# Stores at the end of SyncE's queue, a ring of ten weight chunks, and key/value weights in four chunks

**Profile.** How to read it: one execution, slowest core, us unless ns; L and a number is a source line. 1 busy time by engine, 2 the same in 40 slices (tenths; PEclk the granted TensorE clock), 3 DMA queues, 4 the chain that set the end, 5 groups by cost and what they waited for, 6 DMA issues and landing times.

```text
span 828.1 us, 12144 instructions; the slowest of 8 cores (817.4 to 828.1 us)
## 1 busy us (share of the span) xinstructions
PE 712.3 (86%) x3178; PEld 436.8 (53%) x3178; DVE 660.6 (80%) x683; ACT 564.9 (68%) x630; POOL 89.4 (11%) x85
## 2 busy tenths in 40 slices
PE   3688999998998999798889989889977787787786
PEld 1344766654665788464455545545534333353575
DVE  2669798888778999999787777778877777887876
ACT  4578686776776778477666666668756666676664
POOL 1001004000000131300000101117121000000000
PEclk9979699997898999799999999999999999999998
DMA  8999999999899899999999999999999999999993
GB/s 271 316 350 346 337 336 327 342 346 344 276 303 344 281 335 343 345 339 332 343 344 339 331 341 347 337 330 343 342 316 334 336 347 341 339 337 340 343 331 134
DMA packets 39181, 271.31 MB, mean 328 GB/s; under 512 B 4481, under 2 KB 5025, under 8 KB 6998
## 3 DMA queue, kind: packets, MB, share of 16 engines
q1 hardware_dynamic: 38168, 267.70, 95.6%
q0 software_dynamic: 480, 2.35, 0.8%
q10 hardware_dynamic: 472, 0.51, 0.3%
HBM read 268.98 MB, written 1.55 MB: 327 GB/s over the span
## 4 chain that ended last, share of the span: by engine, by line
PE 40%; DMA 36%; DVE 9%; ACT 6%; issue 6%; POOL 2%; SPq 1%; DVEq 0%; ACTq 0%; POOLq 0%
PE ps L1226 39%; DMA raw<-in_w_stream 34%; DVE w_low L827 7%; ACT w_high L573 5%; POOL v_by_sequence L517 2%; DMA raw<-in_kv_w 2%; PE ps L1337 1%; SPq L372 0%; ACT x_all_T L607 0%; SPq L382 0%; POOL merged L494 0%; DVE x_T L1072 0%; DVE z_c L1045 0%; ACT L676 0%; PE ps L1415 0%
## 5 line engine op out<-in xcount | busy, mean ns | idle before, releaser
L827 DVE TENSOR_TENSOR w_low<-raw,w_high 128x1024 fp32r<-128x1024 f32 x499 | 603.7, 1248 | 145.2 <-ACT w_high L573 140.1
L573 ACT ACTIVATE w_high<-raw 128x1024 fp32r<-128x1024 f32 x497 | 501.7, 1050 | 206.0 <-DMA raw<-in_w_stream 111.6
L1226 PE MATMUL ps<-w_high,x_own_high_low 128*84 128x512 f32 x544 | 194.7, 441 | 20.6 <-ACT w_high L573 19.3
L1226 PE MATMUL ps<-w_low,x_own_high_low 128*84 128x512 f32 x544 | 185.1, 423 | 22.2 <-DVE w_low L827 20.9
L1226 PEld LDWEIGHTS ps<-w_low,x_own_high_low 128*84 128x84 f32 x544 | 80.9, 162 | 95.7 <-issue 69.9
L1226 PEld LDWEIGHTS ps<-w_high,x_own_high_low 128*84 128x84 f32 x544 | 80.4, 162 | 74.2 <-issue 51.5
L1226 PE MATMUL ps<-w_low,u_high_low 128*84 128x512 f32 (+1 forms) x320 | 87.1, 369 | 31.9 <-DVE w_low L827 31.4
L1226 PE MATMUL ps<-w_high,u_high_low 128*84 128x512 f32 (+1 forms) x320 | 85.4, 364 | 5.5 <-ACT w_high L573 5.2
L1226 PEld LDWEIGHTS ps<-w_low,u_high_low 128*84 128x84 f32 x320 | 41.6, 153 | 72.7 <-issue 70.7
L1226 PEld LDWEIGHTS ps<-consts,strip_rows 84*128 84x128 f32 (+1 forms) x544 | 70.1, 202 | 4.8 <-issue 1.0
L1226 PE MATMUL ps<-consts,strip_rows 84*128 84x42 f32 (+1 forms) x544 | 68.1, 288 | 0.2 <-ACT strip_rows L590 0.2
(11 more groups left out here) (263 smaller groups left out, 442.0 us busy)
## 6 DMA issues: line engine op xcount, KB each, us to landing
raw<-in_w_stream SPq DMA_DIRECT2D x245, 1024.0 KB, 16.7
raw<-in_kv_w SPq DMA_DIRECT2D x8, 384.0 KB, 13.3
raw<-in_w_stream SPq DMA_DIRECT2D x6, 512.0 KB, 18.8
x_tok<-in_x_all SPq DMA_DIRECT2D x2, 1024.0 KB, 25.2
C_state<-in_c_state POOLq DMA_DIRECT2D x1, 1032.0 KB, 12.7
c_sample_out<-C_state POOLq DMA_DIRECT2D x1, 1032.0 KB, 13.1
raw<-in_c_own SPq DMA_DIRECT2D x1, 1024.0 KB, 9.0
x_tok<-in_x_all SPq DMA_DIRECT2D x1, 640.0 KB, 33.4
```

Of the source, the lines that this page charges most:

```text
L573: a.activation(wh[:, g % WR], raw[:, n % RING, g % CHUNK], ACT.Copy).then_inc(high_done, 1)
L827: v.tensor_tensor(wl[:, n % RING, g % CHUNK, c], raw[:, n % RING, g % CHUNK, c], wh[:, g % WR, c].bitcast(F32), ALU.subtract).then_inc(low ...
L1226: return nc.tensor.matmul(out, lhsT, rhs, start=start, stop=stop, skip_group_check=True)
```

**Old kernel.**

- median of 3 runs: 831.17 us (825.59 to 845.28)
- profiled execution: 829.91 us
- its span, slowest core: 828.1 us (cores 817.4 to 828.1)
- busy: PE, DVE, ACT, POOL: 712.3, 660.6, 564.9, 89.4 us
- DMA read and written: 268.98 MB, 1.55 MB; 327 GB/s over the span
- chain that ended last: PE 40%, DMA 36%, DVE 9%, ACT 6%

**Reference program.**

```python
z = rmsnorm(x, g_mix) @ w_in + b_in                  # 2048 -> 11272
zq, zk, zv, zi, zf, zo, zu, zc, zb, zga, zgb = split(z)
h, (C_new, n_new, m_new) = mlstm(zq, zk, zv, zi, log_sigmoid(zf))   # chunkwise, state C (256 x 256 per head)
conv_out, conv_state = conv(zc * zu)                 # width 3; the last two rows are an output (z_last)
merged = sigmoid(zga) * ((sigmoid(zo) * h) @ p_a) + sigmoid(zgb) * ((zb * conv_out) @ p_b)
x = x + merged @ w_o
u = relu(rmsnorm(x, g_ffn) @ w_up)                   # 2048 -> 8192
x = x + (u * u) @ w_down
y = rmsnorm(x, g_final)                              # outputs: y, C_new, n_new, m_new, z_last
```

**Modification.** The stores of the states, z_last and m move from GpSimd's queue to the end of SyncE's, behind the last weight transfer and ahead of the store of y. The ring has ten slots. The weights of keys and values come in four chunks of 768 KB (6 KB for a partition) in place of eight of 384 KB; a chunk is used over ten steps, one product every three steps, in place of two neighbouring steps. Room for the slots comes from tiles that share addresses: the prompt's state lies where `q_T` was, and key weights and probabilities where `q_high_low` was, so GpSimd clears the probabilities only when the last k strip is folded. The buffer for GpSimd's transfers shrinks to 4,096 bytes.

```diff
-NKV = 8
+NKV = 4
-KV_EVERY = 12
-KV_AT = [START[ID["up0"]] + KV_EVERY * c for c in range(NKV)]
-KV_END = KV_AT[-1] + KVK - 1
+KV_EVERY = 24
+KV_STEPS = [START[ID["up0"]] + KV_EVERY * (k // KVK) + 3 * (k % KVK) for k in range(KD)]
+KV_AT = KV_STEPS[::KVK]
+KV_END = KV_STEPS[-1]
...
-RING = 8
+RING = 10
...
+        with ExitStack() as gen:
+            cpo = tile("C_prompt", [P, DB, DH + 1], stack=gen)
         qT = tile("q_T", [P, SB, NT])
-        q_hl = tile("q_high_low", [P, SB, M2], F32R)
+        with ExitStack() as gen:
+            q_hl = tile("q_high_low", [P, SB, M2], F32R, stack=gen)
+        Dp = tile("key_weights", [P, TP])
+        Pp = tile("probs", [P, T])
...
                 if n >= RING:
-                    old, o = CHUNKS[n - RING]
-                    if old == "w":
-                        sp.wait_ge(step_used, CHUNK * (o + 1))
+                    old, o, used = CHUNKS[n - RING]
+                    if old != "kv":
+                        sp.wait_ge(step_used, o + used)
                     else:
                         sp.wait_ge(native_used, o + 1)
...
+            sp.wait_ge(s_cnew, len(CR))
+            sp.dma_start(cs_out, cst[:]).then_inc(s_outC, 16)
+            sp.dma_start(cp_out, cpo[:]).then_inc(s_outC, 16)
+            sp.wait_ge(s_zl, 2)
+            sp.dma_start(z_out, zlast[:]).then_inc(s_out, 16)
+            sp.wait_ge(s_row, 1)
+            sp.dma_start(m_out, mo5[:]).then_inc(s_out, 16)
             for s, (k0, k1) in enumerate(Y_PARTS):
                 sp.wait_ge(s_yo, s + 1)
                 sp.dma_start(y_out[:, k0:k1], xg[:, k0:k1]).then_inc(s_outy, 16)
...
-            pool.wait_ge(s_zl, 2)
-            pool.dma_start(z_out, zlast[:]).then_inc(s_out, 16)
...
+            pool.wait_ge(folded, ID["k31"] + 1)
+            g.memset(Pp[:], 0.0).then_inc(s_pz, 1)
...
-            pool.wait_ge(s_row, 1)
-            pool.dma_start(m_out, mo5[:]).then_inc(s_out, 16)
...
-                if s == STORED_AFTER:
-                    pool.wait_ge(s_cnew, len(CR))
-                    pool.dma_start(cp_out, cpo[:]).then_inc(s_outC, 16)
-                    pool.dma_start(cs_out, cst[:]).then_inc(s_outC, 16)
...
             def key_weights2():
+                dve.wait_ge(s_pz, 1)
...
-                    if g == KV_AT[k // KVK] + k % KVK:
+                    if g == KV_STEPS[k]:
                         keys_values(k)
...
-    nc = bass.Bass("TRN2", target_bir_lowering=False)
+    nc = bass.Bass("TRN2", target_bir_lowering=False, dynamic_dma_scratch_size=4096)
```

More of the change, by code:

```diff
@@ L132, with chunks @@
 YB = (KD + 1 + 2) // 3
-NKV = 8
+NKV = 4
 KVK = KD // NKV
-KV_EVERY = 12
-KV_AT = [START[ID["up0"]] + KV_EVERY * c for c in range(NKV)]
-KV_END = KV_AT[-1] + KVK - 1
+KV_EVERY = 24
+KV_STEPS = [START[ID["up0"]] + KV_EVERY * (k // KVK) + 3 * (k % KVK) for k in range(KD)]
+KV_AT = KV_STEPS[::KVK]
+KV_END = KV_STEPS[-1]
 C0 = KV_END + 14
 VALUES_AFTER = min(s for s in range(FF // SW) if END[ID[f"up{s}"]] + 6 > KV_END)
-STORED_AFTER = min(s for s in range(FF // SW) if END[ID[f"up{s}"]] + 6 > C0 + 16)
 R2 = END[ID["wo1"]] + 10
 LEAD = 2
[L144 to L152, removed]
-RING = 8
+OWN_AT = START[ID["v"]]
+def chunks():
+    out, g, kv = [], 0, 0
+    while g < NSTEP:
+        while kv < NKV and KV_AT[kv] + LEAD < g + CHUNK:
+            out.append(("kv", kv, 0))
+            kv += 1
+        end = OWN_AT if g < OWN_AT else OWN_AT + DB if g == OWN_AT else NSTEP
+        n = min(CHUNK, end - g)
+        out.append(("own" if g == OWN_AT else "w", g, n))
+        g += n
+    return out
+CHUNKS = chunks()
+CHUNK_OF = {g: (n, g - g0) for n, (kind, g0, size) in enumerate(CHUNKS) if kind != "kv" for g in range(g0, g0 + size)}
+KV_CHUNK = [n for n, c in enumerate(CHUNKS) if c[0] == "kv"]
+SINGLE = [g for g in range(NSTEP - 6, NSTEP) if CHUNK_OF[g][1] > 0]
+RING = 10
 WR = 4
@@ L206, in build @@
         dec5 = tile("decay_row", [HR, NG])
+        with ExitStack() as gen:
+            cpo = tile("C_prompt", [P, DB, DH + 1], stack=gen)
         qT = tile("q_T", [P, SB, NT])
-        q_hl = tile("q_high_low", [P, SB, M2], F32R)
+        with ExitStack() as gen:
+            q_hl = tile("q_high_low", [P, SB, M2], F32R, stack=gen)
+        Dp = tile("key_weights", [P, TP])
+        Pp = tile("probs", [P, T])
+        tile("under_q_high_low", [P, SB * M2 - TP - T])
         qb_p = tile("q_bk", [P, DB, H, OWN])
@@ L213, in build @@
         qw_hl = tile("q_weighted_high_low", [P, SB, Q2], F32R)
-        Dp = tile("key_weights", [P, TP])
-        Pp = tile("probs", [P, T])
         pcol = tile("cols", [P, 8])
@@ L224, in build @@
         zlast = tile("z_last", [P, SB, 2 * HALO])
-        cpo = tile("C_prompt", [P, DB, DH + 1])
         xaT = tile("x_all_T", [P, KD, T])
@@ L286, in build @@
         landed = [sem(f"chunk_landed{s}") for s in range(RING)]
-        last_landed = [sem(f"second_step_landed{c}") for c in range(LAST)]
+        step_landed = {g: sem(f"step_landed{g - NSTEP}") for g in SINGLE}
         high_done, low_done, step_used = sem("high_done"), sem("low_done"), sem("step_used")
@@ L291, in build @@
         folded, posted = sem("strip_folded"), sem("fold_bank_read")
-        s_set, s_gwz = sem("memsets_done"), sem("gate_w_zeroed")
+        s_set, s_gwz, s_pz = sem("memsets_done"), sem("gate_w_zeroed"), sem("probs_zeroed")
         s_xown, s_con, s_vec, s_small, s_con2 = (sem(n) for n in ("x_own_in", "consts_in", "vecs_in", "small_in",
@@ L355, in load @@
             def load(n):
-                kind, c = CHUNKS[n]
+                kind, g0, size = CHUNKS[n]
                 if n >= RING:
-                    old, o = CHUNKS[n - RING]
-                    if old == "w":
-                        sp.wait_ge(step_used, CHUNK * (o + 1))
+                    old, o, used = CHUNKS[n - RING]
+                    if old != "kv":
+                        sp.wait_ge(step_used, o + used)
                     else:
@@ L364, in load @@
                 to = raw[:, n % RING].rearrange("p c n -> p (c n)")
[L365 to L372, removed]
+                if kind == "w":
+                    row = g0 - (DB if g0 > OWN_AT else 0)
+                    src = w_stream[row * P:(row + size) * P, :].rearrange("(p c) n -> p (c n)", p=P)
+                    first = [g for g in range(g0, g0 + size + 1) if g == g0 + size or g in SINGLE][0] - g0
+                    sp.dma_start(to[:, 0:SW * first], src[:, 0:SW * first]).then_inc(landed[n % RING], 16)
+                    for k in range(first, size):
+                        sp.dma_start(raw[:, n % RING, k], src[:, SW * k:SW * (k + 1)]).then_inc(step_landed[g0 + k], 16)
+                elif kind == "own":
+                    sp.dma_start(to[:, 0:SW * size], c_own).then_inc(landed[n % RING], 16)
                 else:
-                    sp.dma_start(to[:, 0:KVK * KVW], kv_w[c]).then_inc(landed[n % RING], 16)
+                    sp.dma_start(to[:, 0:KVK * KVW], kv_w[g0]).then_inc(landed[n % RING], 16)
             sp.dma_start(xown[:], x_own).then_inc(s_xown, 16)
@@ L405, in _ @@
             g.memset(qw_hl[:].bitcast(F32), 0.0).then_inc(s_qwz, 1)
-            for t in (Pp, Ps):
-                g.memset(t[:], 0.0).then_inc(s_set, 1)
+            g.memset(Ps[:], 0.0).then_inc(s_set, 1)
             pool.dma_start(gwd, gate_w).then_inc(s_gwd, 16)
@@ L559, in split @@
             def split(g):
-                n = CHUNK_OF[("w", g // CHUNK)]
-                if g % CHUNK == 0:
+                n, j = CHUNK_OF[g]
+                if j == 0:
                     act.wait_ge(landed[n % RING], 16 * (n // RING + 1))
-                elif n >= len(CHUNKS) - LAST:
-                    act.wait_ge(last_landed[n - len(CHUNKS)], 16)
+                elif g in SINGLE:
+                    act.wait_ge(step_landed[g], 16)
                 if g >= WR:
@@ L570, in split @@
                         c = slice(HALF * b, HALF * (b + 1))
-                        a.activation(wh[:, g % WR, c], raw[:, n % RING, g % CHUNK, c], ACT.Copy).then_inc(high_done, 1)
+                        a.activation(wh[:, g % WR, c], raw[:, n % RING, j, c], ACT.Copy).then_inc(high_done, 1)
                 else:
-                    a.activation(wh[:, g % WR], raw[:, n % RING, g % CHUNK], ACT.Copy).then_inc(high_done, 1)
+                    a.activation(wh[:, g % WR], raw[:, n % RING, j], ACT.Copy).then_inc(high_done, 1)
             def evacuate(i):
@@ L826, in split @@
                     dve.wait_ge(high_done, g + 1 + b)
-                    v.tensor_tensor(wl[:, n % RING, g % CHUNK, c], raw[:, n % RING, g % CHUNK, c], wh[:, g % WR, c].bitcast(F32),
+                    v.tensor_tensor(wl[:, n % RING, j, c], raw[:, n % RING, j, c], wh[:, g % WR, c].bitcast(F32),
                                     ALU.subtract).then_inc(low_done, 1)
@@ L1256, in weights @@
                 name, last = NAMES[i], STRIPS[i][4] - 1
-                low = wl[:, CHUNK_OF[("w", g // CHUNK)] % RING, g % CHUNK]
```

(24 more changed lines are left out.)

**Forecast.** The prediction took the kernel, where the change acts, to be bound by its own weight transfers. From 829.9 us it took 5.5 for the ring, 3.5 for the stores and 1 for their slice: 820 us, range 812 to 829.

**After the run.** New time over old: 0.9929, so faster.

| | before | changed |
|---|---|---|
| median | 828.76 us (19 runs) | 823.02 us (19 runs) |
| ratio, 95% interval | | 0.9929 [0.9916, 0.9942] |

The change made the kernel 0.71% faster, 5.9 us of 828.8. Some executions of every kernel are longer because the cores of one die show a lower granted clock: ratios and averages over runs leave these out, and in the profiled execution of the changed kernel cores 0 to 3 are such (clock 0.83 to 0.86; two of them took 833.6 and 836.0 us), so it is read on cores 4 to 7, which took 816.9 to 819.0 us. (A granted clock of 1.00 is TensorE's level of 2.4 GHz and 0.50 its level of 1.2 GHz; a value between is a mixture of both over the stretch.)

What follows compares the result with a forecast made beforehand.

Steps and rivals of the forecast that it cites:

- The stores: Out of the weight stream they save 3.5 us at 342 GB/s; behind the last weights they cost nothing.
- the slower rate around them: In the store's slice, 316 GB/s where neighbours have 342 and 334: another microsecond may come back.
- The deeper ring: From 207 to 290 us, two more slots hold another 6.2 us of transfers; 5 to 6 us recovered.
- 8.2 us of empty queue: From 207 to 290 us, DMA shares of 0.84, 0.94 and 0.89 leave 3.4 + 2.5 + 2.3 us without transfers.
- The key/value chunks: The 6 KB rows bring little, as their stretch already ran near 340 GB/s; no term in the sum.
- the way to a slower kernel: Longer-held key/value slots stop SyncE; 5 us dry at each of four chunks gives 840 us; slower by over 2%: 0.04.
- the shared addresses and the later clearing: Tile overlays and later clearing of the probabilities lie off the path; no term in the sum.

**Why the total held while two of its terms did not.**

**The main cause.** The kernel became 5.9 us faster (828.76 to 823.02 us, ratio 0.9929) because the stores left the weight stream, which shortened the cores, and because the deeper ring then brought the slowest core down to the others; the long hold of the key/value slots took some of that back. By the averages below, stores and ring were worth more together than the sum of what each gave alone. They are spans over the runs of each kernel, in us; the first five lines are one set of runs, the next three a second, and the last is the set of the measured times above, in which the cores of the kernel before are on record for one execution only:

| kernel | runs | mean of the eight cores | slowest core | ratio of times |
|---|---|---|---|---|
| before, first set | 19 | 822.0 | 825.7 | 1 |
| stores moved alone | 9 | 818.2 | 824.0 | 0.9958 [0.9922, 0.9994] |
| ten slots alone | 10 | 822.8 | 827.2 | 1.0024 [0.9986, 1.0061] |
| stores moved and ten slots | 5 | 817.0 | 818.9 | 0.9898 [0.9854, 0.9943] |
| whole change with eight slots | 11 | 821.8 | 828.6 | 1.0042 [1.0009, 1.0075] |
| before, second set | 17 | 822.5 | 826.7 | 1 |
| whole change, eight slots, short hold | 7 | 817.6 | 822.7 | 0.9959 [0.9912, 1.0005] |
| whole change, short hold | 11 | 817.8 | 822.3 | 0.9947 [0.9910, 0.9983] |
| whole change | 16 | 817.7 | 819.7 | 0.9929 [0.9916, 0.9942] |

Quotients of these slowest spans differ from the ratios by up to 0.2%, so a microsecond or two between lines says little.

**The stores: right, in size too.** The prediction took 3.5 us for their 1,177 KB at 342 GB/s and 1 us for the slower rate around them. Moved alone they made the mean core 822.0 - 818.2 = 3.8 us shorter and the kernel 3.5 us faster, with an interval of 0.5 to 6.5 us. Behind the last weights they cost nothing that the profile shows: from the last weight split to the end 10.9 us pass on the same core before and after. The Trainium skill says in "DMA: Bandwidth & Descriptors", section "Issuing engines are not separate DMA queues", that transfers run on the same 16 DMA engines whichever engine starts them. The rows agree: from 600 to 640 us, with a store from GpSimd's queue among SyncE's loads, all transfers of a core together made 325 GB/s, against 338 without it. These 13 GB/s over 40 us are 0.5 MB, or 1.5 us, where the prediction had 1 us. With ten slots in place moving the stores was worth more: 5.8 us of the mean core (822.8 to 817.0) and 8.3 us of the slowest (827.2 to 818.9).

**The deeper ring: the mechanism right, the term wrong.** The prediction read 8.2 us of empty queue on the slowest core and booked 5.5 us of it as time of the kernel. The slots do cover the lag: at the same dip of TensorE's clock (0.87, 0.93, 0.97) a core with ten slots and the stores still in the stream lost 1.3 us in place of 8.2 us. But this was one core's loss. The other seven had spans of 817.4 to 823.7 us in that execution, so it bounds the ring's gain at about 4 us. Over the runs ten slots alone gained nothing that can be measured: neither the mean core (822.0 and 822.8 us) nor the slowest (825.7 and 827.2 us) became shorter. In the profiled execution of that kernel the queue no longer set the end of the two slowest cores: their transfers were over by 810 us, they ended at 824.7 and 825.3 us, and TensorE was busy for 8.1 and 8.7 us of the 10 us after 810. Why they had fallen behind stays open.

With the stores moved, the slowest core stood 824.0 - 818.2 = 5.8 us above the mean. Ten slots took it to 1.9 us above, and the slowest core from 824.0 to 818.9 us; all five runs (820.5 to 821.6 us) lie below the fastest of the nine with eight slots (821.7 us). So the 5 us were there, mostly as a gap between cores and not as 8.2 us of empty queue. A second comparison does not repeat it: with large chunks used in four neighbouring steps the slowest core took 822.7 us with eight slots and 822.3 us with ten, as six of the eleven runs with ten slots took 825.8 to 829.3 us and the other five 820.1 to 822.2 us. In five of these six the slowest core had a granted clock of 0.92 to 0.93. So the ring's 5 us are shown for one pair of kernels only. Within the whole change, where the slots also cover the long hold, eight in place of ten cost 1.1% (ratio 1.0042 against 0.9929).

**Why the mean hardly moves.** A core whose queue is empty leaves bandwidth to its neighbour. With the stores moved alone, core 5 fell to 288 and 269 GB/s at 207 and 269 us while core 4, at a DMA share of 0.98, rose to 363 and 360 from the usual 340; with ten slots alone it was 300 on core 0 and 363 on core 1. The loss of one core is in part the gain of the other, and the time is that of the slower one. The Trainium skill, "HBM Reference", section "Specifications (TRN2)", says that the two cores of a domain share its bandwidth, with about 358 GB/s for each when both stream. The rows agree on the sharing; the rate of each was 340 here, 5% below that figure, and up to 363 for one whose neighbour stalled.

**The key/value chunks: wrong.** The prediction gave them nothing in the sum and named their hold only as the way to a slower kernel, with 5 us of dry queue at each chunk. That mechanism is at work. SyncE issues in order, so one slot that is kept for ten steps stops every transfer behind it. With eight slots this cost 7 us (ratio 0.9958 to 1.0042), one core being without transfers for 14.2 us from 331 to 538 us, 3.6 us for each chunk. With the same large chunks used in four neighbouring steps the ratio was 0.9959 again, and SyncE's four waits fell from 66.2 to 23.0 us: it is the hold, not the 768 KB or the 6 KB rows. As this kernel also has the shared addresses and the later clearing, these cost nothing that shows, as predicted. Ten slots hide most of the hold. What is left in the whole change is 2.4 us on core 6 at a clock of 0.78, where a core with the small chunks, at 0.81, lost none. In the times it is 0.9929 against 0.9898, some 2.6 us, but these intervals overlap, so at ten slots its price is not settled.

**The sum.** 5.5 + 3.5 + 1 = 10 us were forecast. The stores and the ring together, without the large chunks, gave 1.0% or 8.4 us by the ratio (interval 4.7 to 12.1) and 6.8 us by the slowest core; the whole change gave 5.9 us. The forecast of 820 us also set out from the one profiled execution, 829.9 us, 1.1 us above the median of 19 runs. That 823 us came so near to 820 is in part luck: the ring's 5.5 us were read from one core of one execution, and they came about only because the stores were moved too.

**What to carry to other kernels.**

Before a stall is booked as gain, look at the spans of all cores, and in more than one execution: a deeper buffer can take the slowest core down to the next one at most, not by its own stall. Here, work that left the shared stream for a tail in which the queue is idle shortened the mean core, and more of that showed in the time once the cores ended close together. In a ring that is issued in order, what counts is how long a slot is held: one late consumer stops all transfers behind it, whatever the size of its chunk.

**What the runs showed that was not expected.**

- A core with a DMA share of 0.98 to 0.99 moved 360 to 363 GB/s while its neighbour (4 and 5, 1 and 0) fell to 269 to 300 GB/s, and 340 otherwise. So a DMA share near 1.00 does not mean that the core's own engines set the rate.
- Ten slots do not cover every dip. At a granted clock of 0.67 from 207 to 228 us, a mixture of 1.2 and 2.4 GHz after 20 us at 1.00 in which TensorE was busy 17.9 us, a core with ten slots was without transfers for 5.2 us.
- Not every low clock costs. In the whole change's 16 runs a pair of neighbouring cores (0 and 1, 2 and 3, and so on) had an average granted clock of 0.92 to 0.93 over the execution 16 times, and its slower core ended at 817.1 to 820.2 us, no later than others. The kernel with ten slots alone had such a pair, or a lower one, in three of its ten runs, and the slower core ended at 830.4 to 834.9 us. Where in these executions the clock was low is not on record, so the cause is open.
- The time of the kernel lies above the longest span of a core, on the mean of the runs by 1.9 us before, 1.8 with the stores alone and 2.2 with stores and ring, but by 3.2 us with the whole change and 3.5 with its eight slots. Where the extra 1.3 us comes from in the two kernels with the long hold is open; it is part of what the large chunks seem to cost.
- In one execution of the kernel with eight slots and the long hold, neighbours ended 10 to 13 us apart: 819.8 and 829.3, 828.5 and 817.0, 815.4 and 828.2, 825.9 and 814.0 us.
